# Moving the first blocks' normalisation, the constants and one weight strip in a two-layer streaming encoder

**Trace summary.** The page is one execution under the profiler, slowest core; times in us unless marked ns, Lnnn a source line. Parts: engine busy times, 40 slices in busy tenths (PEclk is TensorE's granted clock), DMA queues, the critical chain, the costliest instruction groups (busy, mean ns, idle before and its releaser), DMA issues.

```text
span 827.7 us, 13699 instructions; the slowest of 8 cores (819.3 to 827.7 us)
## 1 busy us (share of the span) xinstructions
PE 602.9 (73%) x3731; PEld 322.5 (39%) x3781; DVE 614.0 (74%) x1187; ACT 547.2 (66%) x824; POOL 452.2 (55%) x439
## 2 busy tenths in 40 slices
PE   2455655765687999999877148588888888888664
PEld 1222222332243455555444013344554545555332
DVE  4457999999999899999775115348768776887743
ACT  3559869889797879787666314546676667665520
POOL 1326958868787767676666200334445544555451
PEclk9778889689798999999998659879999999999967
DMA  8991747647563353624132444856456456543321
GB/s 172 162 200 39 177 87 183 176 78 177 116 151 80 88 182 95 187 84 123 61 119 78 129 109 111 143 114 105 125 135 115 106 125 132 118 107 86 82 54 42
DMA packets 124371, 98.36 MB, mean 119 GB/s; under 512 B 102672, under 2 KB 104488, under 8 KB 124297
## 3 DMA queue, kind: packets, MB, share of 16 engines
q1 hardware_dynamic: 119225, 88.05, 42.1%
q0 software_dynamic: 5072, 9.44, 7.8%
HBM read 64.28 MB, written 18.19 MB: 100 GB/s over the span
## 4 chain that ended last, share of the span: by engine, by line
issue 22%; DVE 21%; ACT 19%; PE 15%; DMA 13%; POOL 7%; SPq 2%; DVEq 1%; ACTq 0%; POOLq 0%
DVE TI L971 4%; PE PW L568 4%; DMA X<-x1d 3%; DMA WinX<-w_in_a 3%; PE P L461 3%; DVE TI L992 2%; ACT A L765 2%; PE XP L539 2%; DMA QNT<-QN 2%; POOL PTT L1099 2%; DVE SS L907 2%; PE P L468 2%; ACT PE L674 2%; ACT TI L735 2%; ACT LA L758 2%
## 5 line engine op out<-in xcount | busy, mean ns | idle before, releaser
L1099 POOL TENSOR_TENSOR PTT<-PE,EAB 128x1024 bf16<-128x1024 f32 x68 | 145.3, 2139 | 145.9 <-ACT PE L674 145.9
L971 DVE SCALAR_TENSOR_TENSOR TI<-XP,PVT,TI 128x384 f32<-128x384 f32 (+1 forms) x264 | 152.9, 597 | 38.0 <-ACT TI L735 35.6
L539 PE MATMUL XP<-XNT,WinX 128*128 128x387 bf16 (+1 forms) x704 | 150.4, 365 | 29.2 <-DMA XNT<-XNK 14.2
L674 ACT ACTIVATE PE<-PS,MNEG 128x1024 f32<-128x1024 f32 x68 | 75.2, 1106 | 87.0 <-PE PS L441 87.0
L461 PE MATMUL P<-WinB,X1T 128*128 128x512 bf16 x526 | 129.0, 390 | 4.5 <-DVE X L893 3.1
L992 DVE TENSOR_TENSOR_SCAN TI<-LA,HC,TI 128x384 f32<-128x384 f32 (+1 forms) x88 | 102.4, 1164 | 11.5 <-POOL TI L1141 11.3
L539 PEld LDWEIGHTS XP<-XNT,WinX 128*128 128x128 bf16 x704 | 75.1, 108 | 91.5 <-issue 57.8
L1141 POOL TENSOR_TENSOR TI<-A,TI 128x384 f32<-128x384 f32 (+1 forms) x88 | 97.4, 1106 | 22.2 <-ACT A L765 22.0
L583 PE MATMUL GR<-XCb,WG 128*128 128x384 bf16 (+1 forms) x176 | 45.9, 345 | 64.3 <-ACT LA L758 35.7
L1131 POOL TENSOR_TENSOR A<-LA 128x384 f32<-128x384 f32 (+1 forms) x88 | 91.1, 1035 | 0.0
L568 PE MATMUL PW<-WoutA,HG 128*128 128x512 bf16 (+1 forms) x273 | 68.1, 392 | 30.1 <-POOL HG L1124 21.9
(11 more groups left out here) (136 smaller groups left out, 1058.2 us busy)
## 6 DMA issues: line engine op xcount, KB each, us to landing
XS<-xt SPq DMA_DIRECT2D x32, 512.0 KB, 4.1
x1d<-XR SPq DMA_DIRECT2D x18, 512.0 KB, 2.7
X<-x1d SPq DMA_DIRECT2D x18, 512.0 KB, 4.4
XR<-xt SPq DMA_DIRECT2D x17, 512.0 KB, 3.7
BST<-w_in_b SPq DMA_DIRECT2D x16, 512.0 KB, 5.8
yp<-X SPq DMA_DIRECT2D x16, 512.0 KB, 2.9
WinX<-w_in_a POOLq DMA_DIRECT2D x8, 256.0 KB, 15.2
WinG<-w_in_a POOLq DMA_DIRECT2D x8, 256.0 KB, 4.6
```

Of the source, the lines that this page charges most:

```text
L539: ins = e.matmul(XP[s % NXP][:, 0:n + 3], WinX[:, c, kc, :], XNT[k % 2][:, kc, X0 - 3:X0 + n], start=(kc == 0), stop=(kc == NCH - 1))
L674: e.activation(PX[st % 2][:, :], PS[:, :], AF.Exp, bias=MNEG[:, 0:1])._wait_ge(s_sc, g + 1).then_inc(s_exp, 1)
L971: e.scalar_tensor_tensor(TI[:, s % NTI, 0:n], XP[s % NXP][:, t:t + n], PVT[:, 8 * t + c:8 * t + c + 1], TI[:, s % NTI, 0:n], ALU.mult, ALU ...
L1099: e.tensor_tensor(PTT[st % 2][:, :].rearrange("p (b j q) -> p b j q", b=2, j=4), PX[st % 2][:, :].rearrange("p (b j q) -> p b j q", b=2, j=4),
```

**Timings so far.**

- time, median of 3 runs (lowest to highest): 826.61 us (825.34 to 827.16)
- the profiled execution: its own time: 828.71 us
- its span on the slowest core: 827.7 us (cores: 819.3 to 827.7)
- busy TensorE / VectorE / ScalarE / GpSimd: 602.9 / 614.0 / 547.2 / 452.2 us
- chain that ended last: issue, DVE, ACT, PE, DMA, POOL: 22, 21, 19, 15, 13, 7%
- DMA busy, first eight of 40 slices, in tenths: 8 9 9 1 7 4 7 6
- TensorE busy, first eight slices, in tenths: 2 4 5 5 6 5 5 7

**Reference program.**

```python
def rms_norm(x, g):
    y = x * lax.rsqrt(jnp.mean(x * x, axis=-1, keepdims=True) + EPS) * g

def a_layer(x, ...):                      # layer A, on every row
    u = rms_norm(x, norm_g) @ w_in
    xb, gate = u[..., :D_RNN], u[..., D_RNN:]
    xc, conv_new = causal_conv(xb, conv_hist, conv_w, conv_b)      # 4 taps
    h, h_last = rglru(xc, h0, wa, ba, wx, bx, lam)                 # gates, then a scan over time
    return x + (h * jax.nn.silu(gate)) @ w_out, conv_new, h_last

# layer B: K and V from x, queries, window attention with a distance penalty, gate, output
s = s - slopes * dist                     # kept here as a factor exp(-slope * dist) on exp(s)
o = softmax_with_sink(s) @ v
x = x + (o * silu(gate)) @ b_w_out
```

**Patch.**

- Block 1's three squares and its root go from steps 1 to 3 into step 1, its reciprocal from step 4 to step 1, and its norms and turns from steps 4 to 6 to steps 2 to 4. The loads of block 2's strips of x follow, from steps 4 to 6 to steps 2 to 4. Block 2's squares, root, norms and turns come one step earlier.
- The loads of DISTM and the constants go from before the loop into step 4.
- The distance factors are made in steps 8 to 15 instead of 4 to 11, and their masks are applied on GpSimd in steps 13 to 19 instead of 9 to 15.
- GpSimd's queue issues the third weight strip ahead of its wait for the first turns, not behind it.

The tables are now looked up by strip, since one step may hold several.

```diff
 for _k in range(1, NBLK):
-    _r = {1: 3, 2: 10}.get(_k, 8 * (_k - 1))
+    _r = {1: 1, 2: 9}.get(_k, 8 * (_k - 1))
     ROOT_AT[_r] = _k
-    RECIP_AT[_r + 1] = _k
+    RECIP_AT[_r + (_k > 1)] = _k
     _lite = _k <= FULL0
     for _i in range(3):
-        SSQ_AT[_r - 2 + _i] = 3 * _k + _i
-        NORM_AT[_r + _i + (1 if _lite else 2)] = 3 * _k + _i
-        TURN_AT[_r + _i + (1 if _k < 3 else 2 if _lite else 4)] = 3 * _k + _i
-        if _k + 1 < NBLK:
-            XSL_AT[_r + _i + (1 if _k < 3 else 3)] = 3 * (_k + 1) + _i
+        SSQ_AT[3 * _k + _i] = 1 if _k == 1 else _r - 2 + _i
+        NORM_AT[3 * _k + _i] = _r + _i + (1 if _lite else 2)
+        TURN_AT[3 * _k + _i] = _r + _i + (1 if _k < 3 else 2 if _lite else 4 if _k < NBLK else 6)
+        if _k < NBLK - 1:
+            XSL_AT[3 * (_k + 1) + _i] = _r + _i + (1 if _k < 3 else 3)
...
+def at(table, s):
+    return [q for q in sorted(table) if table[q] == s]
@@ SyncE, before the loop
-        e.dma_start(out=DISTM[:, :], in_=distm).then_inc(s_dist, 16)
-        e.dma_start(out=GK[:, :], in_=knorm.partition_broadcast(128)).then_inc(s_const, 16)
...
+        def load_consts():
+            e.dma_start(out=DISTM[:, :], in_=distm).then_inc(s_dist, 16)
+            e.dma_start(out=GK[:, :], in_=knorm.partition_broadcast(128)).then_inc(s_const, 16)
...
@@ SyncE, in the loop
+            if s < 8 * FULL0 + 8:
+                for q in at(TURN_AT, s):
+                    turn_x(q)
+            if s == 4:
+                load_consts()
+            for q in at(XSL_AT, s):
+                load_xs(q)
@@ ScalarE, in the loop
-            if s in SSQ_AT:
-                ssq(SSQ_AT[s])
+            for q in at(SSQ_AT, s):
+                ssq(q)
+            if s == 1:
+                root3(1)
...
-            if s == 4:
+            if s == 8:
                 e.wait_ge(s_dist, 16)
                 e.wait_ge(s_ss, 6)
-            if 4 <= s < 12:
-                decay(2 * s - 8)
-                decay(2 * s - 7)
+            if 8 <= s < 16:
+                decay(2 * s - 16)
+                decay(2 * s - 15)
...
-            if s in ROOT_AT:
+            if s in ROOT_AT and s > 1:
                 root3(ROOT_AT[s])
@@ GpSimd
         load_wx(1)
+        load_wx(2)
         e.wait_ge(s_xnt[2], 16)
-        load_wx(2)
         load_wg(0)
...
-            if s in (9, 11, 13, 15):
-                g = (s - 9) // 2
+            if s in (13, 15, 17, 19):
+                g = (s - 13) // 2
```

More of the change, by code:

```diff
@@ L297, in sp @@
         load_xs(5)
-        e.dma_start(out=DISTM[:, :], in_=distm).then_inc(s_dist, 16)
-        e.dma_start(out=GK[:, :], in_=knorm.partition_broadcast(128)).then_inc(s_const, 16)
[L300 to L304, removed]
+        def load_consts():
+            e.dma_start(out=DISTM[:, :], in_=distm).then_inc(s_dist, 16)
+            e.dma_start(out=GK[:, :], in_=knorm.partition_broadcast(128)).then_inc(s_const, 16)
+            e.dma_start(out=GQ8[:, :], in_=qnorm.partition_broadcast(128)).then_inc(s_const, 16)
+            e.dma_start(out=SINKE[:, :], in_=sinks.partition_broadcast(128)).then_inc(s_const, 16)
+            e.dma_start(out=KM[:, 0:2], in_=kmask[:, 0:2]).then_inc(s_const, 16)
+            e.dma_start(out=KM[:, 2:3], in_=flag.partition_broadcast(128)).then_inc(s_const, 16)
+            e.dma_start(out=sk[0:128 - NS, :], in_=ck[NS:128, :]).then_inc(s_const, 16)
         def load_x1(v):
@@ L373, in sp @@
             k, c = divmod(s, 8)
[L374 to L379, removed]
+            if s < 8 * FULL0 + 8:
[5 more added lines that the diff above has]
+                load_xs(q)
+            if s >= 8 * FULL0 + 8:
+                for q in at(TURN_AT, s):
+                    turn_x(q)
             if s in JOB_LOAD:
@@ L1031, in dve @@
                                        ALU.mult)._wait_ge(s_thi, j + 1).then_inc(s_ti, 1)
-            if s in NORM_AT:
-                norm(NORM_AT[s])
+            for q in at(NORM_AT, s):
+                norm(q)
             j = s - K_PG
```

**After the run.** The kernel needs nearly the same time, 0.4% less.

Over 14 runs each the changed kernel took 822.50 us (819.94 to 827.50) against 826.74 us before; the ratio of the undisturbed runs is 0.996, 95% interval 0.994 to 0.998, which is 3.3 us less (1.7 to 5.0). In this kernel the slowest of eight cores sets the time, and which one it is changes from run to run. The mean of the eight spans is steadier: 815.0 us over the 14 runs of the changed kernel, 820.1 us over 18 runs of the kernel before that were taken beside the last two experiments, so 5.1 us less. Disturbed (slow) runs are left out of the ratios, the mean spans and the experiments' times: three of the 14 runs of the kernel before, without which its median is 826.61 us, most of its runs beside the first four experiments, which therefore have no ratio, and one run each of the first and the last experiment.

What follows compares the result with a forecast made beforehand. In the first 120 us the kernel was taken as bound first by transfers and only later by its engines. The terms -7.5 + 0.5 + 1 = -6 us gave 820.6 us, between 816.0 and 825.5 us.

Steps and rivals of the forecast that it cites:

- the main step: Before block 1: its norms and turns hide behind the weights at steps 2 to 4, removing its wait, 7.5 us gained.
- the last turn: Block 1's last turned strip was expected to land at about 47 us.
- pair 0: Weight stretch: moving constants and DISTM gains some 1 to 2 us; block 2's two 512 KB strips give about that back.
- The third strip ahead of the turns: Start of block 0: the third weight strip may lengthen the first turns by about 0.5 us.
- The distance factors: Steps 12 to 15: two more factor activations each, 2.9 us on ScalarE, of which about 1 us reaches the end.
- Three squares in step 1: Danger in step 1: ScalarE late by three squares; with crowded weights and full factor cost, the kernel ends near 829 us.
- The sum: Whole kernel: -7.5 + 0.5 + 1 = -6 us, so 820.6 us.

Runs made afterwards that it cites:

- the last two experiments: Changed kernel with only the constants' and DISTM loads before the loop again: 826.34 us; changed kernel with blocks 1 and 2's norms, turns and loads in old steps: 830.37 us.
- the first four experiments: Changed kernel with third strip behind turns: 819.2, 821.9, 825.2 us; constants, factors, masks back: 824.95 us; masks left out: 817.07 us; only norms moved: 823.58 us.
- the first and the last experiment: Changed kernel with third weight strip behind the turns again: 819.2, 821.9, 825.2 us; with blocks 1 and 2's norms, turns and loads in old steps: 830.37 us.

**Why the prediction was right, and where its terms were off.**

The forecast was 820.6 us, between 816.0 and 825.5 us; measured were 822.5 us. The direction and the range held. Of the terms, the main one held, and two others did not: the forecast gained too little at the start of block 1 and gave back too little behind it, and the two errors cancel in part. That the total came so close is in part luck.

Below, "step n" is the start of ScalarE's first conversion of that step, the mean of the eight cores of one traced execution, good to about 1 us. Step 8 is the beginning of block 1, step 87 the end of layer A. A mean span is the mean of the eight cores over all undisturbed runs: 820.1 us for the kernel before, 815.0 us for the changed one.

**The main cause, as forecast.** The kernel is faster because block 1 no longer waits for its turned strips. Before, TensorE sat idle for 7.66 us for them on the slowest core, behind the last matmuls of block 0 and ahead of the first of block 1 at 58.88 us; the mean of the eight cores was 7.6 us. In the changed kernel it was 0.1 us. So the main step, to hide the norms and turns of block 1 behind the weights for a gain of 7.5 us, was right in mechanism and in size. One part of it was not: the last turn was to land at about 47 us, and it landed at 53.4 us on the slowest core (mean 49.4 us). There was no wait all the same, since TensorE itself reached block 1 only then.

With the squares, root, norms and turns put back in their old steps and all else kept as changed, the wait came back, as 11.6 us in the mean of the cores, step 8 came 8.1 us later (60.9 against 52.8 us), and the kernel took 830.4 us, with a mean span 8.4 us longer. These 8.4 us are what the move is worth beside the other changes, not by itself. With the norms moved but constants, factors and third strip as before, the mean span was 818.0 us, only 2.1 us less than before. And the other changes without the moved norms made it 3.3 us longer, 823.4 us. Each needs the other.

**The constants against the extra strips of x: "call this pair 0".** This is the term that was most off in front of block 1. It was argued that taking DISTM and the constants out of the weights' stretch would gain 1 to 2 us and that block 2's strips of x, now loaded there, would eat it. With only the loads of the constants put back before the loop, block 0's last matmuls ended 1.3 us later in the mean of the cores (51.1 against 49.8 us), which is the size forecast. But TensorE then waited another 3.8 us for block 1's turns. Step 8 came at 57.2 us instead of 52.8 us, and the mean span was 4.0 us longer; by the ratios to the kernel before it was 2 us. The reason is one the forecast had not: the turns of block 1 had moved into the weights' stretch, and in every core they landed only when the last weight strip had landed, the first of them 0.6 to 1.1 us behind it. With the constants in front, that strip landed at 48.3 us instead of 43.2 us, and the last turn at 54.5 us instead of 49.4 us. So what holds the turns up is the weights that the constants push back: the constants themselves had landed at 45.3 us on the slowest core, 4.9 us ahead of the last weights and 5.6 us ahead of the first turn.

**The third strip ahead of the turns: "about 0.5 us".** The sign was right, the size too small. Block 0's turns took 8.7 us to land instead of 4.4 us on the slowest cores (median of the three), and step 0 came 3.4 us later than with the strip put back. Of this about 2 us were left at steps 8 and 87; in the mean span over all runs 0.9 us are seen, which is within the scatter. Nor did the strip bring the weights earlier, as the forecast had it: their last strip landed at 43.2 us with this change and at 42.3 us without. This part of the change is no gain, and probably a small loss.

**The distance factors: 2.9 us more for ScalarE, "of which about 1 us should reach the end".** Between step 8 and step 24 the changed kernel took 79.2 us against 74.1 us before, so 5.1 us were given back. The forecast looked at ScalarE's activations and left out the other half of that part: GpSimd's four masks, 2.13 us each, which moved from steps 9 to 15 into steps 13 to 19. With the masks left out that stretch took 75.0 us and the kernel 817.1 us. Of the eight kernels traced, the four with masks in steps 13 to 19 took 38.5 to 39.4 us from step 16 to 24, the four with earlier masks or none 35.3 to 36.9 us. So having the last two masks in that stretch costs about 2.4 us, half of what is given back. Of the other half part goes with the norms: the kernel with the norms moved alone also needed 2.8 us more than before from step 8 to 24. One suspect can be ruled out: in the changed kernel VectorE waited 3.6 to 6.4 us in step 8, on every core, for a strip of layer B's weights that is now issued behind the constants (5.42 us on the slowest core, issued at 54.89 against 51.06 us before). With the loads of the constants put back before the loop that wait was 0.4 us at most, and steps 8 to 24 still took 78.8 us. The rest no run took apart.

**Three squares in step 1.** They were named as a danger only. Step 1 came 8.1 us later (33.3 against 25.3 us), since its conversion stands behind block 1's third strip of x; by step 3 the changed kernel was 2.9 us ahead all the same, because steps 1 and 2 had their matmuls done and followed at once, and before, step 3 and the later ones had waited for weights. The danger was real, though: with squares, norms, turns and strips of x in their old steps and all else as changed, step 1 came at 26.7 us and block 0's last matmuls ended at 46.5 us instead of 49.8 us. Up to 3.3 us of block 0 are thus the price of the moved jobs, some of it scatter, as the turns of block 0, ahead of any of them, had landed 1.2 us sooner in that trace.

**The sum.** At step 8 the forecast had 7.5 less 0.5, so 7.0 us ahead; measured were 10.7 us. By TensorE's rows, block 1's first matmuls came 10.8 us sooner in the mean of the cores (49.9 against 60.7 us): 7.5 us because the wait is gone, and 3.3 us because block 0 ended sooner (49.8 against 53.1 us), which the forecast put at nothing. Behind step 8 the forecast gave back 1 us; measured were 5.1 us. What was left at step 87, 5.7 us, is close to the 6 us of the forecast, and 5.1 us are left in the mean span. The median of the slowest core shows 4.1 us of it and the ratio 3.3 us (1.7 to 5.0).

**What to carry to other kernels.**

When a job is brought forward into a stretch that is bound by transfers, look at what its own transfers will meet there. The same three turns took about 4 us each (median) in the changed kernel and 10 to 11 us with the constants in front of the last weights, because they landed only behind the last of those weights; what helped was to shorten the line ahead of them. In the mean spans, moving the jobs alone gave 2.1 us and together with clearing their way 5.1 us. And when something is pushed out of a crowded start, follow every engine's share of it: the factors looked like 0.7 us a step of ScalarE, but of the 2.1 us masks on GpSimd that went with them some landed where TensorE waits for GpSimd's casts. A mark in each step, such as the first conversion, read on all cores of each trace, showed where microseconds are won and lost that the kernel's time alone, with a spread of some 5 us, could not; it resolves about 1 us, and one trace can lie some us off the mean of its kernel's runs.

**What the runs showed of the hardware.**

- A transposing DMA can hold its issuing queue for long. SyncE needed about 1.24 us to issue one when little else was under way; the same instruction took 5.74 us at 14.64 us in the changed kernel, and with the constants' loads before the loop SyncE's timeline has 7.74 us at 41.70 us:

```profile
38.27 2.18 SPq L272 DMA_TRANSPOSE XNT<-XNK  x1
40.55 0.63 SPq L260 DMA_DIRECT2D XS<-xt  x1
41.70 7.74 SPq L272 DMA_TRANSPOSE XNT<-XNK  x1
```

The ordinary load between them took 0.63 us, so what is behind such a turn in SyncE's order, here block 2's strips of x and layer B's weights, starts that much later too.

- A turn on SyncE's queue, issued while strips of weights were under way on GpSimd's, landed only 0.4 to 1.1 us behind the last of them, in all eight cores of six kernels, whether it was issued some 4 us ahead of that (5.1 us from issue to landing) or 12 us ahead (12.7 us). Why it does not overtake them no run shows.

- The slowest core is not always the same one, and the eight spans of one run differ by 14 us (808.4 to 822.6 us in the changed kernel), with no data passed between the cores; the means of eight over 14 runs lay within 812.9 to 816.2 us.
